# Sixteen gathered rows added on TensorE during each gate round of a product-key retrieval layer

## The chip, the cores and the metric

The kernel runs on one core of a Trainium2 chip. The metric is the device time of one execution in microseconds (us); smaller is better.

## The reference

One encoder layer over 512 tokens of width 1024, all in float32. The first half (a spatial-gating group and a retention group, an output projection and a layer norm) makes h. It is not touched here. The second half is the retrieval layer:

```python
q = (h @ w_q).reshape(b, s, 8, 2, 128)              # 8 heads, two half-queries
scores = einsum('bshpd,hpnd->bshpn', q, sub_keys)   # 128 keys for each half
top_s, top_i = top_k(scores, 16)
cand_s = top_s[..., 0, :, None] + top_s[..., 1, None, :]
best_s, best_pos = top_k(cand_s, 16)                # 16 of 256 pairs: one of 16384 experts each
gates = softmax(best_s)
act = gelu(einsum('td,ted->te', x, u_tab[idx]))     # 8 * 16 = 128 experts per token
ffn = einsum('te,ted->td', gates * act, v_tab[idx])
x = layer_norm(ALPHA * h + ffn)
```

## The kernel before

**Two ways to do the retrieval.** The 512 tokens are four tiles of 128. For the first two tiles (GATHERED = 2) the rows that each token chose are gathered one expert slot at a time: a row here is one slot for 128 tokens, 128 x 1024 float32 (512 KB), fetched by an indirect DMA that GpSimd issues. There are 2 tiles x 8 heads x 16 slots = 256 such rows (ROWS), each once from the u table and once from the v table. Sixteen rows with the same head and tile are a unit, u = n // 16. For the last two tiles (DENSE = 256 tokens) TensorE computes with all 16384 experts, in two rounds of 64 blocks of 128 experts.

**A round, on TensorE (the JOBS list of `static_jobs`, in order).** First 32 act jobs: each multiplies two u blocks of 512 KB with the tokens (L1064), and ScalarE puts the gelu of the result in X (L619). Then 32 gate jobs: they make, with one-hot float16 matrices, the gate value of each token and expert for 8 tokens at a time (L1271, 16 small matmuls). Then 64 expert jobs: X times one v block of 512 KB, summed in PSUM banks 0 to 3 (L1116, four 128x512 float32 matmuls a block, each of which shows as two MATMUL records in the trace). The u and v blocks come through a ring of 8 buffers that SyncE's queue fills as TensorE frees them (L443). The gate jobs take PSUM banks 4 to 7 in turn.

**The order of VectorE.** It is written out by hand in one loop over n from 0 to ROWS + LAG, with LAG = 32. Step n does `product_row(n)` (the dot product of u row n with h, L921) and `add_row(n - 32)` (the running sum takes v row n - 32 times its weight, L942). Ahead of the first row of each unit `weights(u)` forms the 16 weights from exponentials and gelus that ScalarE computes (L524, L539); those gelu jobs stand at chosen places among TensorE's act jobs in ScalarE's order (the dictionary `during`). `wgt` has two slots, used by units in turn. At n = 70 and n = 190 (ROUND_ROW) the loop does a whole gate round before it goes on:

```python
for g in range(first, first + PER_ROW):      # 32 groups
    gate_rows(r, g)                          # one-hots L958, L959, then L964; TensorE waits for s_oh
    if g:
        dense_weights(r, g - 1)              # X *= gates from PSUM, L988; frees the bank
```

`gate_rows` waits, ahead of L964, until TensorE has done the group before. TensorE's expert jobs of the round wait for the end of the loop (s_wgtd, L1035).

**The order of GpSimd.** One loop as well: `gather_u(n)`, then `gather_v(n - 32)`. Both have rings of 6 buffers: a u row waits until the dot product six rows back is done (L494), a v row until the sum has taken the row six back (L504). While VectorE is in a gate round nothing is added, and so no row is fetched.

After the last row VectorE does the layer norm of tile 1 and of the two dense tiles, and the results are stored. The norm of tile 0 stands at n = 160.

## Time and profile before

| | |
|---|---|
| runs, median (lowest to highest) | 1707.33 us (1702.99 to 1707.59), 3 runs |
| profiled execution, its own time | 1712.57 us |
| its span in the trace | 1710.8 us |
| TensorE busy | 1391.3 us, 81% |
| VectorE busy | 1207.0 us, 71% |
| GpSimd busy | 614.5 us, 36% |
| ScalarE busy | 175.1 us, 10% |
| moved by DMA | 444 MB, mean 260 GB/s |

The chain of work that ended last is 60% TensorE, 15% VectorE, 8% DMA and 10% "issue" (time in which an engine waited for nothing that the profile shows). A busy share is an average over very different stretches: a table of windows, one per stage, says more. The granted clock is a share of TensorE's full 2.4 GHz; 0.50 is 1.2 GHz.

### The profile page before, as it was taken

Reading aid. Unit: us, or ns where it says so; the run is one execution under the profiler, and the core shown is the slowest. Engines: PE = TensorE matmul, PEld = TensorE weight load, DVE = VectorE, ACT = ScalarE, POOL = GpSimd, SP = SyncE. Lnnn points to the kernel's source line nnn. Section 1 sums busy time; section 2 is a strip of 40 time slices with the busy share of each in tenths; the row PEclk is TensorE's granted clock in tenths of the full one; section 3 lists DMA queues with packets and bytes.
Section 4 is the critical chain, followed back from the end, with each engine's and each line's share of the span. In section 5 each row is a group of like instructions: output and inputs, shape, how many; then the busy total and the mean of one; then the engine's idle time right before and its main releaser. Section 6 shows DMA issues by size and latency. Waiting matters only on the chain.

```text
span 1710.8 us, 17254 instructions
## 1 busy us (share of the span) xinstructions
PE 1391.3 (81%) x5898; PEld 947.4 (55%) x5898; DVE 1207.0 (71%) x2526; ACT 175.1 (10%) x272; POOL 614.5 (36%) x548
## 2 busy tenths in 40 slices
PE   8999899999999786479999967558598469899900
PEld 6787566887777575344444555447477344344400
DVE  5753647788888926998677589781801999856798
ACT  3232001112010112000000000101002000000000
POOL 2342102323343601035464466360500026544671
PEclk9999999999999897579999987789899569899955
DMA  7220514658888964049999999895953029999993
GB/s 245 87 99 1 197 51 158 210 183 334 319 311 296 352 245 148 1 164 409 409 409 410 409 409 380 340 359 196 353 172 123 1 75 383 409 409 409 410 361 146
DMA packets 136710, 444.17 MB, mean 260 GB/s; under 512 B 13616, under 2 KB 26416, under 8 KB 136624
## 3 DMA queue, kind: packets, MB, share of 16 engines
q0 software_dynamic: 73728, 268.47, 40.7%
q1 hardware_dynamic: 62320, 173.56, 27.8%
q8 instruction: 47, 0.77, 0.2%
q10 hardware_dynamic: 576, 1.05, 0.2%
q14 instruction: 39, 0.32, 0.1%
HBM read 440.93 MB, written 2.10 MB: 259 GB/s over the span
## 4 chain that ended last, share of the span: by engine, by line
PE 60%; DVE 15%; issue 10%; DMA 8%; POOL 3%; DVEq 3%; ACT 1%; ACTq 0%; SPq 0%
PE ps L1064 37%; PE ps L1116 13%; DMA big<-in_peer_v_dram,idx 8%; PE ps L1081 6%; DVE ohi L964 3%; DVE pool_mem L988 3%; POOL big L504 2%; DVE y L959 2%; DVE y L942 2%; DVE big L921 1%; DVEq L960 1%; PE ps L1222 1%; PE ps L1249 1%; PE ps L1203 1%; DVE nw L664 1%
## 5 line engine op out<-in xcount | busy, mean ns | idle before, releaser
L494 POOL DMA_INDIRECT big<-in_peer_u_dram,idx x256 | 280.2, 1095 | 753.1 <-DVE dots L921 630.1
L942 DVE SCALAR_TENSOR_TENSOR y<-big,wgt,y 128x1024 f32<-128x1024 f32 x256 | 328.3, 1282 | 56.3 <-DMA big<-in_peer_v_dram,idx 47.0
L921 DVE CUSTOM_DVE_ANT_0 big<-big,xh 128x1024 f32<-128x1024 f32 x256 | 312.0, 1225 | 71.2 <-DMA big<-in_peer_u_dram,idx 43.6
L504 POOL DMA_INDIRECT big<-in_peer_v_dram,idx x256 | 273.4, 1068 | 172.1 <-DVE y L942 105.6
L1064 PE MATMUL ps<-xT,big 128*128 128x256 f32 x1024 | 248.0, 397 | 61.5 <-issue 59.2
L1064 PEld LDWEIGHTS ps<-xT,big 128*128 128x128 f32 x1024 | 197.1, 198 | 112.4 <-issue 86.1
L1116 PE MATMUL ps<-big,pool_mem 128*128 128x512 f32 x512 | 222.3, 592 | 0.0
L1116 PEld LDWEIGHTS ps<-big,pool_mem 128*128 128x128 f32 x512 | 97.3, 190 | 122.5 <-issue 122.5
L1064 PE MATMUL ps<-xT 128*128 128x256 f32 x512 | 126.0, 402 | 35.5 <-issue 34.3
L1271 PE MATMUL ps<-ohi,y 128*128 128x64 f16 x1024 | 73.8, 241 | 88.8 <-DVEq L969 88.6
L1064 PEld LDWEIGHTS ps<-xT 128*128 128x128 f32 x512 | 99.9, 200 | 61.6 <-issue 47.8
L1271 PEld LDWEIGHTS ps<-ohi,y 128*128 128x128 f16 x1024 | 64.7, 125 | 98.2 <-issue 98.2
L1116 PE MATMUL ps<-xT,pool_mem 128*128 128x512 f32 x256 | 112.5, 592 | 0.0
L964 DVE TENSOR_TENSOR ohi<-work,pieces 128x1024 f16<-128x1024 f16 x64 | 44.3, 692 | 85.6 <-PE ps L1271 80.6
L1064 PE MATMUL ps<-xT,pool_mem 128*128 128x256 f32 (+1 forms) x512 | 101.5, 357 | 1.8 <-ACTq L591 1.5
L619 ACT ACTIVATE pool_mem<-ps 128x512 f32<-128x512 f32 x64 | 38.2, 597 | 618.1 <-PE ps L1064 452.6
L1064 PEld LDWEIGHTS ps<-xT,pool_mem 128*128 128x128 f32 x512 | 87.3, 193 | 12.0 <-issue 2.4
L1081 PE MATMUL ps<-weight_parts,x_hi 128*128 128x512 f32 x320 | 82.8, 404 | 0.8 <-ACT weight_parts L520 0.8
L1116 PEld LDWEIGHTS ps<-xT,pool_mem 128*128 128x128 f32 x256 | 48.6, 190 | 61.2 <-issue 61.2
L378 POOL TENSOR_TENSOR weight_parts<-big,weight_parts 128x1024 fp32r<-128x1024 f32 x20 | 49.0, 2472 | 82.8 <-ACT weight_parts L520 82.8
L1064 PE MATMUL ps<-xT,wr 128*128 128x256 f32 x256 | 60.3, 390 | 13.4 <-issue 13.4
L1116 PE MATMUL ps<-wr,pool_mem 128*128 128x512 f32 x128 | 64.5, 642 | 7.3 <-issue 5.7
(194 smaller groups left out, 1430.5 us busy)
## 6 DMA issues: line engine op xcount, KB each, us to landing
big<-u_blocks_dram SPq DMA_DIRECT2D x64, 512.0 KB
big<-in_peer_v_dram SPq DMA_DIRECT2D x64, 512.0 KB
xT<-u_blocks_dram SPq DMA_DIRECT2D x32, 512.0 KB
xT<-in_peer_v_dram SPq DMA_DIRECT2D x32, 512.0 KB
big<-in_w_in_dram SPq DMA_DIRECT2D x24, 512.0 KB, 5.8
pool_mem<-in_peer_w_q_dram SPq DMA_DIRECT2D x12, 1024.0 KB
wr<-u_blocks_dram SPq DMA_DIRECT2D x16, 512.0 KB
y<-u_blocks_dram SPq DMA_DIRECT2D x16, 512.0 KB
```

What stands on the lines that cost most here:

```text
L378: return engine.tensor_tensor(w_lo(g)[:, ks, :], w_full(g)[:, ks, :], w_hi(g)[:, ks, :].bitcast(f32), ALU.subtract)
L494: nc.gpsimd.indirect_dma_start(urow[n % RING], None, peer_u2, bass.IndirectOffsetOnAxis(ap=idx[:, u, e:e + 1], axis=0)).then_inc(s_u[n % R ...
L504: nc.gpsimd.indirect_dma_start(vrow[n % RING], None, peer_v2, bass.IndirectOffsetOnAxis(ap=idx[:, u, e:e + 1], axis=0)).then_inc(s_v[n % R ...
L619: A.activation(X[:, i:i + 2, :], bank.rearrange("p (i n) -> p i n", i=2), ACT.Gelu).then_inc(free[b], 1)
L921: V.tensor_tensor_reduce(out=urow[n % RING], in0=urow[n % RING], in1=xh[:, u // PH * D:(u // PH + 1) * D], scale=1.0, scalar=0.0, op0=ALU. ...
L942: V.scalar_tensor_tensor(acc_rows[t], vrow[n % RING], wgt[:, u % 2, e:e + 1], acc_rows[t], ALU.mult, ALU.add).then_inc(s_vadd, 1)
L964: V.tensor_tensor(ohi[:].rearrange("p q c n t -> p q c (n t)"), eqi.rearrange("p q n t -> p q (n t)").unsqueeze(2).broadcast_to([P, 2, PIE ...
L988: V.scalar_tensor_tensor(x3, ps[:, b, :].rearrange("p (t i) -> p i t", t=8), 1.0 / GATE_SCALE, x3, ALU.mult, ALU.mult).then_inc(free[b], 1)
L1064: last = T.matmul(dst, lhs(i), rhs(i), start=(i == 0), stop=(i == n - 1))
L1081: last = T.matmul(dst, *((a, b_) if x_left else (b_, a)), start=(n == 0 and k == 0), stop=(n == 2 and k == KC - 1))
L1116: last = T.matmul(acc[a][:, half * 512:(half + 1) * 512], X[:, i, a * P:(a + 1) * P], rows_v[:, half * 512:(half + 1) * 512], start=(r == ...
L1271: last = T.matmul(bank[:, t * HALF:(t + 1) * HALF], ohj[:, g % 2, t // 4, :, t % 4], ohi[:, t // 4, c, :, t % 4], start=(c == 0), stop=(c ...
```

## The change

In each round 16 rows (ADDED_BY_PE: 38 to 53 in round 0, 158 to 173 in round 1; they are the next that VectorE would add after the round) are added by TensorE. After each second gate job it multiplies the diagonal matrix of the row's weights with the v row, 128x128 times two halves of 128x512, float32, and sums all 16 rows in banks 6 and 7. ScalarE makes the diagonals (identity times the weight of each token), into two buffers. VectorE forms the weights ahead of the round and adds the two banks to the running sum behind it. GpSimd issues 16 v gathers (44 to 59, 164 to 179) ahead of `gather_u(76)` and `gather_u(196)`; they wait for rows that TensorE has added. Gate jobs now alternate between banks 4 and 5. The gelu of unit 10 moves ahead, into the act jobs of round 1.

```diff
+PE_ROWS = 16
+ADDED_BY_PE = [[r0 - LAG + k for k in range(PE_ROWS)] for r0 in ROUND_ROW]
@@ static_jobs
-    during = {(0, 2): 0, (0, 9): 1, (0, 20): 2, (0, 30): 3, (1, 0): 7, (1, 8): 8, (1, 17): 9}
+    during = {(0, 2): 0, (0, 9): 1, (0, 20): 2, (0, 30): 3, (1, 0): 7, (1, 8): 8, (1, 17): 9, (1, 28): 10}
+        add("vsum", r, 0, by="dve")
+        add("vsum", r, 1, by="dve")
         for n in range(GROUPS):
+            if n % 2 == 1:
+                jobs.append(("diag", (r, n // 2), None))
             add("gate", r, n, by="dve")
-        for u in range(4, 7) if r == 0 else range(10, GUNITS):
+        for u in range(4, 7) if r == 0 else range(11, GUNITS):
             jobs.append(("gelu", (u,), None))
+        elif kind == "gate":
+            b = 4 + arg[1] % 2
+        elif kind == "vsum":
+            b = 6 + arg[1]
@@ GpSimd
-                if n >= RING:
-                    pool.wait_ge(s_vadd, n - RING + 1)
+                if n >= RING and n - RING in ADDED_BY_PE[0] + ADDED_BY_PE[1]:
+                    pool.wait_ge(s_padd, pe_added_before(n - RING + 1))
+                elif n >= RING:
+                    pool.wait_ge(s_vadd, dve_added_before(n - RING + 1))
...
             for n in range(ROWS + LAG):
+                for r0 in ROUND_ROW:
+                    if n == r0 + RING:
+                        for row in range(n - LAG, n - LAG + PE_ROWS):
+                            gather_v(row)
                 if n < ROWS:
                     gather_u(n)
-                if n >= LAG:
+                if n >= LAG and not any(0 <= n - r0 - RING < PE_ROWS for r0 in ROUND_ROW):
                     gather_v(n - LAG)
@@ ScalarE
+                if kind == "diag":
+                    r, k = arg
+                    row = ADDED_BY_PE[r][k]
+                    u, e = divmod(row, TOPK)
+                    if k == 0:
+                        act.wait_ge(s_wpe, r + 1)
+                    if r or k >= 2:
+                        act.wait_ge(s_padd, r * PE_ROWS + k - 1)
+                    A.activation(diag[:, k % 2, :], ident[:], ACT.Copy, scale=wgt[:, u % 2, e:e + 1]
+                                 ).then_inc(s_diag, 1)
+                    continue
@@ VectorE
-                if e == 0:
+                if e == 0 and u * TOPK not in ADDED_BY_PE[0] + ADDED_BY_PE[1]:
                     weights(u)
...
+            def add_sums(r):
+                z = acc_rows[ADDED_BY_PE[r][0] // (PH * TOPK)]
+                for half in range(2):
+                    b, used_ = BANK["vsum", r, half]
+                    dve.wait_ge(full[b], used_ + 1)
+                    c = slice(half * 512, (half + 1) * 512)
+                    V.tensor_tensor(z[:, c], ps[:, b, :], z[:, c], ALU.add).then_inc(free[b], 1)
+                fence()
...
+                    if n == ROUND_ROW[r]:
+                        for row in ADDED_BY_PE[r]:
+                            if row % TOPK == 0:
+                                weights(row // TOPK)
+                        fence().then_inc(s_wpe, 1)
...
                             fence().then_inc(s_wgtd, 1)
+                            add_sums(r)
                 if n < ROWS:
                     product_row(n)
-                if n >= LAG:
+                if n >= LAG and n - LAG not in ADDED_BY_PE[0] + ADDED_BY_PE[1]:
                     add_row(n - LAG)
@@ TensorE, behind a gate job
+                if kind == "gate" and arg[1] % 2 == 1:
+                    r, k = arg[0], arg[1] // 2
+                    row = ADDED_BY_PE[r][k]
+                    pe.wait_ge(s_v[row % RING], 16 * (1 + row // RING))
+                    pe.wait_ge(s_diag, r * PE_ROWS + k + 1)
+                    for half in range(2):
+                        last = T.matmul(ps[:, 6 + half, :], diag[:, k % 2, :],
+                                        vrow[row % RING][:, half * 512:(half + 1) * 512],
+                                        start=(k == 0), stop=(k == PE_ROWS - 1))
+                        if k == PE_ROWS - 1:
+                            last.then_inc(full[6 + half], 1)
+                    T.drain().then_inc(s_padd, 1)
```

## Rows read from the trace of the kernel before

**Rows 1.** The page, the span in 40 equal slices (43 us each).

```profile
PEclk9999999999999897579999987789899569899955
DMA  7220514658888964049999999895953029999993
```

**Rows 2.** Windows, one per stage: length, then busy time of each engine, clock, DMA, GB/s.

```profile
core 0: us, PE busy (x) PEld busy (x) DVE busy (x) ACT busy (x) POOL busy (x), PEclk, DMA share, GB/s
661.50:746.90 85.40, 37.84 (x519) 33.04 (x518) 75.33 (x131) 4.67 (x9) 0.00 (x0) 0.53 0.02 7
746.90:969.50 222.60, 222.56 (x513) 98.45 (x514) 167.08 (x288) 6.58 (x11) 120.25 (x114) 0.99 1.01 399
969.50:1240.00 270.50, 181.96 (x721) 143.90 (x719) 197.75 (x367) 22.68 (x37) 132.28 (x127) 0.84 0.90 343
1240.00:1317.80 77.80, 73.26 (x304) 58.25 (x304) 0.00 (x0) 5.54 (x10) 0.00 (x0) 0.95 0.47 157
1317.80:1397.60 79.80, 36.88 (x512) 32.30 (x512) 71.56 (x123) 6.59 (x10) 0.00 (x0) 0.53 0.02 7
1397.60:1629.40 231.80, 225.68 (x512) 98.77 (x512) 174.78 (x272) 12.73 (x20) 129.63 (x123) 0.97 1.00 394
1629.40:1683.80 54.40, 0.00 (x0) 0.00 (x0) 48.45 (x45) 0.22 (x1) 36.91 (x30) 0.53 0.92 338
```

**Rows 3.** The chain that ended last, expert stage and a stall of the act jobs: start, length.

```profile
746.94 222.59 PE ps L1116 x512
...
1070.65 18.84 issue
```

**Rows 4.** Timeline of VectorE and TensorE over one group of gate round 0.

```profile
693.56 0.69 DVE L964 TENSOR_TENSOR ohi<-work,pieces 128x1024 f16<-128x1024 f16 x1
694.37 0.69 DVE L988 SCALAR_TENSOR_TENSOR pool_mem<-ps,pool_mem 128x512 f32<-128x512 f32 x1
...
694.42 1.15 PE L1271 MATMUL ps<-ohi,y 128*128 128x64 f16 x16 [1.35 <-DVEq L969]
694.98 0.41 DVE L958 TENSOR_TENSOR work<-selT,grid 128x512 f16<-128x512 f16 x1
695.31 0.68 DVE L959 TENSOR_TENSOR y<-selT,grid 128x1024 f16<-128x1024 f16 x1
696.07 0.69 DVE L964 TENSOR_TENSOR ohi<-work,pieces 128x1024 f16<-128x1024 f16 x1
```

**Rows 5.** The page, costliest groups: one v row added, one v row's gather issued.

```profile
L942 DVE SCALAR_TENSOR_TENSOR y<-big,wgt,y 128x1024 f32<-128x1024 f32 x256 | 328.3, 1282 | 56.3 <-DMA big<-in_peer_v_dram,idx 47.0
L504 POOL DMA_INDIRECT big<-in_peer_v_dram,idx x256 | 273.4, 1068 | 172.1 <-DVE y L942 105.6
```

**Rows 6.** Waits of VectorE in the act stage of round 1: total us, times, longest.

```profile
DVE rsum L927 <- ACT best L524: 45.5, 2, 37.3
```

**Rows 7.** Lines of VectorE from 1629.4 to 1683.8 us: count, busy, mean ns, idle before.

```profile
L942 DVE SCALAR_TENSOR_TENSOR y<-big,wgt,y 128x1024 f32<-128x1024 f32 x35 | 44.9, 1284 | 5.3 <-DMA big<-in_peer_v_dram,idx 2.9
```

**Rows 8.** Timeline of TensorE: the first matmuls of the expert stage, and two act jobs.

```profile
746.94 6.29 PE L1116 MATMUL ps<-wr,pool_mem 128*128 128x512 f32 x8 [0.83 <-DVEq L1035]
...
977.05 7.49 PE L1064 MATMUL ps<-xT 128*128 128x256 f32 x32 [0.26 <-issue]
984.79 7.49 PE L1064 MATMUL ps<-xT,big 128*128 128x256 f32 x32 [0.26 <-issue]
```

**Rows 9.** Lines of ScalarE from 661 to 664 us: a copy of 128x128.

```profile
L520 ACT ACTIVATE work<-ps 128x128 f32<-128x128 f32 x2 | 0.5, 272 | 0.0
```

**Rows 10.** Windows around the changes of TensorE's clock, columns as in rows 2.

```profile
1317.70:1322.20 4.50, 2.31 (x32) 2.00 (x32) 2.88 (x5) 4.34 (x7) 0.00 (x0) 1.00 0.35 117
1322.20:1397.60 75.40, 34.57 (x480) 30.30 (x480) 68.68 (x119) 2.35 (x4) 0.00 (x0) 0.50 0.00 1
746.90:752.20 5.30, 5.26 (x6) 2.19 (x7) 4.91 (x7) 0.00 (x0) 3.07 (x3) 0.50 0.21 44
752.20:757.40 5.20, 5.20 (x14) 2.31 (x13) 4.94 (x7) 0.00 (x0) 3.98 (x5) 1.00 0.93 336
```

More of the change, by code:

```diff
@@ L23, with pe_added_before, dve_added_before @@
 LAG = 2 * TOPK
+PE_ROWS = 16
 ROUND_ROW = (70, 190)
 PER_ROW = 32
+ADDED_BY_PE = [[r0 - LAG + k for k in range(PE_ROWS)] for r0 in ROUND_ROW]
+def pe_added_before(n):
+    return sum(row < n for rows in ADDED_BY_PE for row in rows)
+def dve_added_before(n):
+    return n - pe_added_before(n)
 def chosen_before(n):
@@ L173, in static_jobs @@
     for i, (kind, arg, by) in enumerate(jobs):
-        if kind in ("split", "norm", "scale", "gelu", "gates", "expert"):
+        if kind in ("split", "norm", "scale", "gelu", "gates", "expert", "diag"):
             placed.append((kind, arg, by, None, None))
@@ L299, in layer @@
         ident = sb("ident", [P, P])
+        diag = sb("diag", [P, 2, P])
         iota = sb("iota", [P, NK])
@@ L366, in layer @@
         s_vdone = sem("experts_added")
+        s_wpe, s_diag, s_padd = sem("weights_for_diagonals"), sem("diagonal_ready"), sem("vrows_added_by_pe")
         s_ln2, s_out = sem("output_ready"), sem("output_stored")
@@ L1103, in _ @@
             for kind, arg, by, b, n in JOBS:
-                if kind in ("split", "norm", "scale", "gelu", "gates"):
+                if kind in ("split", "norm", "scale", "gelu", "gates", "diag"):
                     continue
@@ L1122, in _ @@
                     pe.wait_ge(free[b], n)
+                if kind == "vsum":
+                    continue
                 bank = ps[:, b, :]
```

## The prediction

> **What bounds the kernel now.** I read the 40 slices first [rows 1]: DMA runs at its limit in two long stretches and stands at 0 in two short ones, which are also the two where TensorE's clock is low. Those are the gate rounds. Then the windows by stage [rows 2]. Gate round 0 (661.5 to 746.9) moves nothing, and VectorE is busy 75.3 of 85.4 us. In the expert stage (222.6 us) TensorE is busy without a break and is the bound; DMA is full at 399 GB/s, and what TensorE's v blocks leave goes to the gathers. In the act stage of round 1 (969.5 to 1317.8, 348 us) an act job takes 7.75 us where nothing stops it [rows 8], so 32 take 248: the other 100 us are stalls, all while gathers run (the longest is 18.8 us [rows 3]). From 1240 VectorE has no work and TensorE none of these stalls. Round 1 is like round 0. After it DMA is full at 394 GB/s again, and at the end, from 1629.4, VectorE alone is left, adding its last 35 rows in 54.4 us [rows 2, 7]. So a gathered row costs time twice: in the act stage, through TensorE, and behind round 1, directly; in the two rounds it would cost DMA nothing.
>
> **What the change takes away.** 32 of 256 `add_row` leave VectorE, 16 ahead of each of the two bound stretches, and the 32 v gathers that refill the ring run in the rounds. Per row that is 1.28 us of VectorE [rows 5], and 512 KB at 399 GB/s, 1.31 us of a full DMA [rows 2]. The two are nearly equal, so it matters little which of them is the limit.
> - Behind round 0: the expert stage stays TensorE's 222.6 us, but VectorE ends it some 8 steps further on. It has 16 rows less to gather in the act stage. The time is the stalls' time as long as DMA is the cause: 16 x 1.28 = **-20.5 us**. Bounds: 0, if VectorE then only waits longer for the gelu of units 8 and 9, for which it already waits 45.5 us [rows 6]; -30, if the stalls, 100 us for some 126 gathers, shrink with the stretch in which they can happen. I take 20.5, because the gelus that it waits for come from the same act jobs and so move ahead with them.
> - Behind round 1: DMA full, then the tail. 16 x 1.28 = 20.5 by VectorE, 16 x 54.4/35 = 24.9 by the tail's pace; I take **-22**. TensorE's experts end 54 us ahead of the last add, so they stay hidden.
>
> **What it adds in the rounds.** Now a group takes 2.51 us, all of it VectorE's (L964 at 693.56, the next at 696.07), and TensorE's 16 small matmuls end at 695.57, 0.50 us before L964 needs them [rows 4]. Put L964 of an odd group at 0: TensorE has the gate job from 0.86 to 2.01. Then come two matmuls of 128x512, four records. A record takes 222.59 / 512 = 0.435 us at full clock [rows 3], so 1.74 us; at half clock 6 records fill 5.3 us [rows 10], so 3.5 us. For the waits, the weight load and the drain I take 0.2 us: nothing to 0.3, by the 0.26 us between act jobs, which also have a drain [rows 8]. The next gate job of 1.15 us follows, and the L964 after it is due at 5.02.
> - Full clock: 2.01 + 1.94 + 1.15 = 5.10, so 0.1 us late, with the hand-over 0.15. Times 32 pairs: **+5** (bounds 0 and 8).
> - Half clock: 2.01 + 3.7 + 1.15 = 6.86, 1.85 us late for each pair.
>
> Which clock holds is the open term. In the old rounds it is 0.50: at the start of round 1 it is 1.00 while TensorE is busy 2.31 of 4.5 us, and then 0.50 for 75 us at 34.57 of 75.4, 46% busy, with gaps of 1.35 us [rows 4, 10]. At the start of the expert stage 5.3 us of unbroken matmuls bring 1.00 back [rows 10]. With the change a pair of groups has 1.15 + 1.74 + 1.15 = 4.04 us of work in some 5.2 us at full clock, 78%, its longest gap 0.9 us; at half clock it is 5.8 in 6.9, 84%, in one unbroken run. That is nearer to the dense stretches than to the old rounds, so the likeliest case is the full clock for most pairs, but the small matmuls may count for less than their busy time, and 0.9 us is a gap as well. The Trainium skill (TensorE: Matmul & The Clock Gate, "What's actually happening") says that low clock is the default and activity releases it. By that alone the sum is the full-clock one.
>
> The rest is small. The diagonal is a 128x128 ScalarE copy, 0.27 us [rows 9], one for each 5 us, made one ahead: hidden; if not, 0.3 us a pair. The v row is in the ring six ahead (30 us), and GpSimd, idle in the rounds, issues one in 1.07 us [rows 5]: hidden. `gather_u(76)` and `gather_u(196)` stand behind 16 v gathers in GpSimd's queue, but need VectorE's first dot product after the round anyway. The gelus of units 4 to 6 and 11 wait on ScalarE behind the diagonals; they are due 24 rows or more later. The gelu of unit 10 hides between act jobs, some 23 us ahead of the round. Two PSUM banks instead of four for the gates suffice, since L988 frees a bank two groups ahead. On the path: `weights(3)` ahead of round 0, a bit under one L988 (0.69 us [rows 4]), **+0.6**. The 16th pair of matmuls ends 1.94 us behind the last gate job, where the experts used to start after 0.83 [rows 8], so **+1.1** in round 0; in round 1 it is VectorE that waits for it and then adds two banks, each like L988, **+2.5**. Against that the experts of round 0 start at full clock: 8 records took 6.29 us instead of 3.48 [rows 8], **-2.8**.
>
> Sum: -20.5 - 22 + 5 + 0.6 + 1.1 + 2.5 - 2.8 = -36.1. The profiled execution took 1712.6, so 1676.5; it lies 5.2 above the median of the runs, so **1671 us**.
>
> **The rivals.**
> - **The clock goes on falling (slower).** Place: the 32 pairs. Each pair at half clock costs 1.85 instead of 0.15 us, and each round then ends with a slow pair, and the experts start slow: 4.6 us more in round 0 and 1.8 in round 1. From (36.1 - 6.4) / 1.7 = 17 or 18 slow pairs on, the gain is gone. If 26 of 32 are slow: -42.5 + 49 + 0.6 + 2.9 + 4.3 = +14, **1721 us**. For it: the old rounds, 46% busy, stayed at 0.50 for 75 us at a time [rows 10], and the small matmuls alone fill one stretch of 3.2 us in each pair. Against it: the numbers above. The Trainium skill (same page, "A second HAM failure mode: psum-queue depth-cycling") describes this: short idle gaps between groups of matmuls make the clock go to and fro, and throughput pays for each change. The trace shows the falling half of it, a loss with gaps of 1.35 us. Chance 0.25.
> - **The act stage gives nothing back.** VectorE reaches units 8 and 9 sooner and waits for their gelu, 45.5 us becoming 65 [rows 6], and TensorE's stalls stay. Against it: a stall needs a full DMA, and there is less to move. -36 + 20 = -16, **1691 us**. Chance 0.15.
> - **The stalls shrink more than the DMA time does**, by 30 us or more, **1660 us** or less. Chance 0.05.
> - **No difference**: gathers made in the rounds slow VectorE's 80 us down, or the rows run late for their slots, and the gain goes there, **1707 us**. Nothing in the trace shows a gather beside L964. Chance 0.05.
>
> The forecast has the remaining 0.50. For the range I go down to 1656 (the -30 of the middle, or the 24.9 of the tail with no delay in the rounds) and up to 1722, which takes in the slow-clock case at 26 of 32 pairs; all 32 slow would be 1732. The likeliest case by itself is 1660 to 1684. A measurement of this kernel tells 0.3%, about 5 us, from no change. Faster: 0.50 + 0.15 + 0.05 = 0.70; within 0.3%: 0.06, the last case and a piece of the first rival; slower: 0.24.
>
> **What would show it.** In the profile after: (1) clock in the windows of the rounds near 1.00, and their length 85 to 90 us instead of 85.4 and 79.8 (near 110 would be the first rival); (2) the L1271 job behind a pair of matmuls starts 1.9 us behind the one before it, not 3.7; (3) DMA moves about 8 MB in each round; (4) from the first expert to the end of the act jobs about 550 us instead of 571, with fewer stalls; equal length and a longer wait for ScalarE's exponentials would be the second rival; (5) from the first expert of round 1 to the last add 265 us instead of 286. The forecast is wrong if the rounds grow by over 15 us each, or if (4) does not shrink.

## The result and the profile after

The changed kernel takes 1718.5 us (median of 42 runs), the kernel before 1704.3 us in the same comparison: ratio 1.0079, 95% interval 1.0050 to 1.0108. It is **slower**, by 0.8%, where the prediction said 1671 us and faster. Ratios leave out the runs that lie over 1.5% above the fastest of their kernel; both profiled executions are among these here, and so is one of 5169.6 us, which no trace explains. The profiled execution took 1732.0 us of its own (span 1729.8), against 1712.6 (1710.8): 19 us more, 55 us away from the -36.1 of the sum.

The page of the changed kernel, to be laid beside [rows 1]: the span in 40 slices of 43 us.

```profile
PEclk9999999999999898779999999879898779965998
DMA  6220524658888964229999999995943229999990
```

DMA has work in both rounds now, and is at 9 in one run of slices behind each. The clock row has mostly 7s in the rounds, where the old one had 5 to 7, and a new dip (65) close to the end. Windows by stage, columns as in [rows 2]: gate round 0, experts, act stage of round 1, gate round 1, from the first expert to the last add, and two stretches behind it.

```profile
668.31:777.50 109.19, 90.76 (x576) 50.33 (x576) 73.60 (x127) 8.62 (x18) 14.15 (x16) 0.74 0.25 73
777.50:999.50 222.00, 220.07 (x512) 97.37 (x513) 170.59 (x329) 6.58 (x11) 121.58 (x110) 1.00 1.00 395
999.50:1316.20 316.70, 244.64 (x1025) 194.62 (x1023) 174.74 (x312) 31.43 (x52) 120.47 (x115) 0.91 0.82 310
1316.20:1425.90 109.70, 91.32 (x577) 50.21 (x577) 72.51 (x125) 9.72 (x21) 14.05 (x15) 0.75 0.26 77
1425.90:1687.00 261.10, 217.04 (x459) 91.07 (x460) 201.17 (x299) 12.94 (x21) 147.84 (x137) 0.86 0.99 390
1687.00:1710.30 23.30, 23.29 (x55) 10.03 (x53) 6.07 (x17) 0.00 (x0) 0.00 (x0) 1.00 0.06 23
1710.30:1729.80 19.50, 0.00 (x0) 0.00 (x0) 14.72 (x38) 0.00 (x0) 0.00 (x0) 0.63 0.14 54
```

Counted from the first gate job to the first expert (not with the rest of VectorE's preparation that the windows of [rows 2] hold), by the starts and ends in the two timelines, the span comes apart so (us):

| stage | before | after | difference |
|---|---|---|---|
| up to the first gate job | 666.8 | 668.3 | +1.5 |
| gate round 0 | 80.1 | 109.2 | +29.1 |
| experts of round 0 | 222.6 | 222.2 | -0.4 |
| act stage of round 1 | 348.3 | 316.6 | -31.7 |
| gate round 1 | 79.8 | 109.5 | +29.7 |
| first expert to last add | 286.1 | 261.1 | -25.0 |
| behind the last add | 27.0 | 42.8 | +15.8 |

Both stages that were to gain are shorter, by somewhat more than forecast. The rounds took 59 us more, where 5 were put down for the late gate jobs. And at the end TensorE's experts, which used to end 55 us ahead of the last add, end 23 us behind it.

**Inside a round.** Timeline of the changed kernel, a pair of groups of round 0, to be laid beside [rows 4].

```profile
670.37 1.16 PE L1328 MATMUL ps<-ohi,y 128*128 128x64 f16 x16 [0.91 <-DVEq L1008]
...
671.35 3.44 PE L1338 MATMUL ps<-big,diag 128*128 128x512 f32 x4
...
675.02 1.15 PE L1328 MATMUL ps<-ohi,y 128*128 128x64 f16 x16 [0.23 <-issue]
...
676.21 0.69 DVE L1003 TENSOR_TENSOR ohi<-work,pieces 128x1024 f16<-128x1024 f16 x1 [1.68 <-PE ps L1328]
...
678.05 3.50 PE L1338 MATMUL ps<-big,diag 128*128 128x512 f32 x4
```

The four records of a row take 3.44 us, the next gate job starts behind them, and VectorE's L1003 waits 1.68 us for it. The next pair begins 6.7 us after this one (678.05 behind 671.35), near the 6.86 us that the prediction worked out for half clock. All 32 pairs are like this one: their bursts of four records take 3.4 to 3.6 us each, in both rounds. Windows of the same pairs, a burst of 128x512 matmuls and the small gate matmuls in turn:

```profile
671.35:674.80 3.45, 3.44 (x7) 1.13 (x5) 2.98 (x6) 0.00 (x0) 0.00 (x0) 0.57 0.00 0
674.80:678.05 3.25, 2.13 (x32) 2.01 (x33) 1.73 (x4) 0.40 (x1) 0.94 (x1) 0.96 0.39 92
678.05:681.55 3.50, 3.50 (x8) 1.15 (x5) 2.90 (x5) 0.00 (x0) 0.00 (x0) 0.55 0.16 64
681.55:684.83 3.28, 2.14 (x33) 2.02 (x33) 1.74 (x4) 0.40 (x1) 0.94 (x1) 0.96 0.37 92
```

The granted clock is not low in the round, and not high: it goes to and fro once in each pair, and the wrong way round. It is at 0.5 (1.2 GHz) in the bursts, whose length depends on it, and at 1.0 (2.4 GHz) while the gate matmuls run, which take 1.15 us at either ([rows 4] has them at 0.50). It has fallen behind each stretch of gate matmuls, and has risen behind each burst. So a mean clock of 0.74 costs as much as 0.50 would. The Trainium skill (TensorE: Matmul & The Clock Gate, "A second HAM failure mode: psum-queue depth-cycling") describes a clock that goes to and fro where TensorE idles briefly between groups of matmuls. The trace agrees in the to and fro, with idle gaps of 0.2 and 0.9 us in a pair; that it can lock onto the order of the work in this way is this trace's.

**At the end.** Windows of the changed kernel in the last stage:

```profile
1450.00:1525.00 75.00, 72.41 (x169) 31.69 (x167) 62.63 (x109) 6.36 (x10) 47.64 (x47) 1.00 1.01 397
1525.00:1600.00 75.00, 34.59 (x40) 10.88 (x41) 65.18 (x83) 3.18 (x5) 56.24 (x53) 0.57 1.03 409
```

In the second one TensorE runs 40 records where it ran 169. Its timeline there has mostly one record at a time, with 1 to 2.5 us of nothing between:

```profile
1523.84 0.62 PE L1171 MATMUL ps<-xT,pool_mem 128*128 128x512 f32 x1 [2.04 <-issue]
1525.97 1.01 PE L1171 MATMUL ps<-big,pool_mem 128*128 128x512 f32 x1 [1.51 <-issue]
1528.79 1.01 PE L1171 MATMUL ps<-big,pool_mem 128*128 128x512 f32 x1 [1.81 <-issue]
```

DMA queues from 1525 to 1600, packets, MB and share; q0 carries the gathers, q1 the blocks of TensorE:

```profile
q0 software_dynamic: 7703, 28.05, 93.8%
q1 hardware_dynamic: 720, 2.62, 8.8%
```

The gathers have nearly the whole of DMA, and the blocks 2.6 MB in 75 us. A TensorE that is not held up uses 64 blocks of 512 KB in 222 us [rows 3], 11 MB in 75.

It would be natural to say that the blocks come late, but they don't. SyncE asks for a block as soon as TensorE has used the one eight before it. In this stretch it asked at 1521.74 and then not before 1543.50:

```profile
1521.74 0.33 SPq L465 DMA_DIRECT2D big<-in_peer_v_dram  x1
1543.50 0.33 SPq L465 DMA_DIRECT2D wr<-in_peer_v_dram  x1
```

The last packet of the first of these two ended at 1527.5, and from 1529 to 1543 the gathers' queue is the only one that carries anything, while the ring of 8 blocks is full:

```profile
q0 software_dynamic: 1575, 5.74, 102.7%
```

The gaps also lie in the wrong place for late blocks. TensorE can wait for a block only ahead of the first of its eight records, but of the 43.6 us in gaps over 0.3 us, 38.4 (26 gaps of 30) lie between two records of one block. So few blocks were loaded because TensorE used few. The trace names nothing that it waited for ("issue").

What VectorE waits for at the end (waits of VectorE, total us, times, longest):

```profile
DVE xh L1106 <- PEq L1352: 16.3, 1, 16.3
```

### The profile page after: what moved, and what is told of

The parts are those of the page before. It is cut to its first block, busy times and chain, and to the rows that moved or that the text cites. A ratio compares the mean times of both kernels' runs of the same rounds, so it can differ in the third digit from the quotient of the medians.

```text
span 1729.8 us, 17553 instructions
## 1 busy us (share of the span) xinstructions
PE 1503.1 (87%) x6026; PEld 978.8 (57%) x6026; DVE 1167.7 (68%) x2498; ACT 187.8 (11%) x304; POOL 613.5 (35%) x548
## 4 chain that ended last, share of the span: by engine, by line
PE 69%; issue 18%; PEld 6%; DVE 5%; DVEq 1%; ACT 1%; PEldq 0%; DMA 0%; POOL 0%; ACTq 0%; SPq 0%
PE ps L1119 36%; PE ps L1171 13%; PE ps L1338 6%; PE ps L1136 6%; PEld ps L1171 6%; PE ps L1328 4%; DVE ohi L1003 1%; PE ps L1279 1%; PE ps L1306 1%; PE ps L1260 1%; PE ps L1234 1%; DVE nw L703 1%; PEldq L1352 0%; DVE nw L697 0%; DVEq L714 0%
## 5 line engine op out<-in xcount | busy, mean ns | idle before, releaser
L516 POOL DMA_INDIRECT big<-in_peer_u_dram,idx x256 | 290.2, 1134 | 481.4 <-DVE dots L960 352.7
L528 POOL DMA_INDIRECT big<-in_peer_v_dram,idx x256 | 262.4, 1025 | 441.6 <-PEq L1343 284.7
L981 DVE SCALAR_TENSOR_TENSOR y<-big,wgt,y 128x1024 f32<-128x1024 f32 x224 | 287.3, 1283 | 57.9 <-DMA big<-in_peer_v_dram,idx 54.1
L1171 PE MATMUL ps<-big,pool_mem 128*128 128x512 f32 x512 | 235.3, 611 | 30.1 <-issue 30.0
L1119 PE MATMUL ps<-xT 128*128 128x256 f32 x512 | 118.5, 384 | 7.7 <-issue 6.5
L1338 PE MATMUL ps<-big,diag 128*128 128x512 f32 x128 | 114.0, 1045 | 0.0
L1328 PEld LDWEIGHTS ps<-ohi,y 128*128 128x128 f16 x1024 | 64.4, 118 | 87.5 <-issue 87.5
L1119 PEld LDWEIGHTS ps<-xT 128*128 128x128 f32 x512 | 94.6, 190 | 31.6 <-issue 20.0
L1003 DVE TENSOR_TENSOR ohi<-work,pieces 128x1024 f16<-128x1024 f16 x64 | 44.3, 692 | 76.6 <-PE ps L1328 74.2
L1119 PEld LDWEIGHTS ps<-xT,pool_mem 128*128 128x128 f32 x512 | 87.3, 193 | 12.0 <-issue 2.4
```

The lines of the kernel that those rows point to most:

```text
L516: nc.gpsimd.indirect_dma_start(urow[n % RING], None, peer_u2, bass.IndirectOffsetOnAxis(ap=idx[:, u, e:e + 1], axis=0)).then_inc(s_u[n % R ...
L528: nc.gpsimd.indirect_dma_start(vrow[n % RING], None, peer_v2, bass.IndirectOffsetOnAxis(ap=idx[:, u, e:e + 1], axis=0)).then_inc(s_v[n % R ...
L981: V.scalar_tensor_tensor(acc_rows[t], vrow[n % RING], wgt[:, u % 2, e:e + 1], acc_rows[t], ALU.mult, ALU.add).then_inc(s_vadd, 1)
L1003: V.tensor_tensor(ohi[:].rearrange("p q c n t -> p q c (n t)"), eqi.rearrange("p q n t -> p q (n t)").unsqueeze(2).broadcast_to([P, 2, PIE ...
L1119: last = T.matmul(dst, lhs(i), rhs(i), start=(i == 0), stop=(i == n - 1))
L1171: last = T.matmul(acc[a][:, half * 512:(half + 1) * 512], X[:, i, a * P:(a + 1) * P], rows_v[:, half * 512:(half + 1) * 512], start=(r == ...
```

## The experiments

Every ratio is to the kernel before on the same chip, whose median there lies between 1681 and 1708 us; medians of different chips are not compared. "Round 0 / 1" are from first gate job to first expert; "end" is the stretch behind the last add; all stages are of the profiled execution.

| kernel | median us | ratio (95%) | round 0 / 1 | act stage | last stage | end |
|---|---|---|---|---|---|---|
| b1_before | 1707.3 | one run | 80.1 / 79.9 | 339.3 | 285.7 | 27.0 |
| b2_after | 1716.7 | one run | 109.0 / 107.2 | 316.6 | 265.8 | 26.7 |
| e1_split | 1669.1 | 0.9873 (0.9826-0.9920) | 81.0 / 79.8 | 321.4 | 260.5 | 42.0 |
| e2_narrow | 1668.5 | 0.9864 (0.9801-0.9927) | 79.9 / 79.7 | 318.2 | 261.7 | 43.3 |
| e3_round0 | 1713.4 | 1.0136 (1.0073-1.0199) | 109.1 / 79.8 | 321.6 | 287.1 | 27.1 |
| e4_round1 | 1687.6 | 0.9964 (0.9909-1.0019) | 80.1 / 87.3 | 311.2 | 268.7 | 27.0 |
| f3_uneven | 1669.0 | 0.9788 (0.9735-0.9842) | 82.6 / 81.3 | 321.5 | 264.3 | 26.8 |
| e5_pace_last | 1660.7 | 0.9875 (0.9852-0.9898) | 80.3 / 79.9 | 314.5 | 266.7 | 26.7 |
| e6_pace_mid | 1609.2 | 0.9585 (0.9550-0.9620) | 80.3 / 79.8 | 265.4 | 262.9 | 26.7 |
| e7_pace_both | 1611.7 | 0.9579 (0.9543-0.9615) | 80.3 / 79.8 | 267.2 | 266.9 | 26.7 |
| f1_before_paced | 1628.7 | 0.9536 (0.9489-0.9584) | 80.1 / 79.8 | 265.4 | 285.2 | 27.0 |
| f2_after_paced | 1650.0 | 0.9657 (0.9603-0.9710) | 109.9 / 88.7 | 265.5 | 265.8 | 26.8 |
| f4_warm6 | 1660.3 | 0.9759 (0.9603-0.9915) | 109.8 / 108.5 | 263.8 | 268.3 | 26.7 |
| f4_warm3 | 1647.8 | 0.9662 (0.9465-0.9858) | 89.2 / 87.1 | 262.8 | 268.1 | 26.8 |
| f5_mixed | 1644.8 | 0.9697 (0.9607-0.9788) | 98.9 / 97.0 | 265.6 | 266.9 | 26.7 |
| g1_before_paced | 1625.5 | 0.9540 (0.9504-0.9576) | 80.1 / 80.9 | 254.7 | 286.2 | 27.0 |
| g2_split_paced | 1617.9 | 0.9467 (0.9435-0.9499) | 80.3 / 79.8 | 265.9 | 259.0 | 44.6 |

### The rounds: is it the clock?

**e1_split.** The same work, one half of a row behind each gate job instead of a whole row behind each second one.

```diff
-                if kind == "gate" and arg[1] % 2 == 1:
-                    r, k = arg[0], arg[1] // 2
+                if kind == "gate":
+                    r, k, half = arg[0], arg[1] // 2, arg[1] % 2
...
-                    for half in range(2):
-                        last = T.matmul(ps[:, 6 + half, :], diag[:, k % 2, :],
...
+                    last = T.matmul(ps[:, 6 + half, :], diag[:, k % 2, :],
```

> The same 32 rows, but each gate job is followed by one half of a row (one 128x512 float32 matmul, two records) instead of every second one by a whole row. Theory A (what lengthened the rounds is that the clock is at 1.2 GHz whenever the diagonal matmuls run: 3.5 us a row instead of 1.7): with work spread evenly TensorE has 1.15 + 0.87 us in every 2.5 us group, the clock stays at 1.00 and a group stays 2.5 us: rounds of 81 to 86 us instead of 115 and 110, total 50 to 60 us below the changed kernel, about 0.97 to 0.98 of the kernel before. Rival B (the clock falls whatever the order): 1.15 + 1.75 + 0.25 = 3.15 us a group, rounds of 101 to 104 us, total 1700, within 0.5% of before. Rival C (the hand-overs, diagonal, drain and slot, take the time, not the matmuls): pairs of groups stay at 6.8 us, no change.

**e2_narrow.** Whole rows, but the matmuls through the diagonals cover 16 columns of each half; the kernel leaves out the other 496.

```diff
-                        last = T.matmul(ps[:, 6 + half, :], diag[:, k % 2, :],
-                                        vrow[row % RING][:, half * 512:(half + 1) * 512],
+                        last = T.matmul(ps[:, 6 + half, 0:16], diag[:, k % 2, :],
+                                        vrow[row % RING][:, half * 512:half * 512 + 16],
```

> The diagonal matmuls take 16 columns instead of 512 (the other 496 columns of each half are left out, so the sums of the 32 rows are not formed); every wait, diagonal, gather and hand-over of the change stays. Theory A: the rounds are back at 82 to 84 us, the clock in them at 0.50 again, total about 60 us below the changed kernel, near 0.975 of before. Rival C (hand-overs): pairs of groups still 6 us or more and the total near that of the changed kernel.

Windows of round 0, first e1_split:

```profile
668.30:749.30 81.00, 67.80 (x576) 41.04 (x577) 73.11 (x126) 8.59 (x18) 14.40 (x16) 0.96 0.32 98
```

and e2_narrow:

```profile
670.90:750.80 79.90, 50.09 (x577) 46.55 (x577) 72.98 (x126) 8.59 (x18) 14.30 (x16) 0.50 0.33 100
```

Both rounds are back at 80 us. e2_narrow shows that nothing but the length of the large matmuls costs anything: the gathers, the diagonals, the drains, two banks instead of four for the gates are all in it. e1_split shows that the whole of the large matmuls also fits, with the clock at 0.96. TensorE is busy 67.80 of 81.0 us in it, 84%, and 90.76 of 109.19 us, 83%, in the changed kernel's round, so the busy share of a round does not tell its clock.

**e3_round0 and e4_round1.** The change made for one round alone; the other is as before.

```diff
-ADDED_BY_PE = [[r0 - LAG + k for k in range(PE_ROWS)] for r0 in ROUND_ROW]
+ACTIVE = (0,)
+ADDED_BY_PE = [[r0 - LAG + k for k in range(PE_ROWS)] if r in ACTIVE else []
+               for r, r0 in enumerate(ROUND_ROW)]
```

> Rows are added by TensorE in round 0 alone. If the loss and the gain are both local: round 0 115 us (+30), the act stage of round 1 some 20 to 32 us shorter than 348, everything from round 1 on as before (80, 286 and 27 us): total within 0.3% of before, 1.000. If the shorter act stage in the changed kernel was chance: +30 us, 1.017.

> Rows are added by TensorE in round 1 alone. Stages up to round 1 as before (1318 us), round 1 110 us (+30), from the first expert to the last add 261 us instead of 286 (-25). If TensorE's experts end last as in the changed kernel (starved of blocks while VectorE goes at full pace), another +16: total +20 us, 1.012. If that was a feature of one execution only: +5 us, 1.003.

e3_round0 has the slow round (109.1 us). Its ratio of 1.0136 is 23 us (12 to 34), and its round alone costs 29, so by the times its 16 rows give back only some 6 us in the act stage (-5 to 17): nearer to the expectation in which the shorter act stage of the profile is chance. e4_round1 runs the identical order of work in its round and takes 87.3 us: in its timeline the row's records take 1.95 us and the pairs 5.2, and only 3 of the 16 bursts take over 3 us.

```profile
1312.66 1.95 PE L1342 MATMUL ps<-big,diag 128*128 128x512 f32 x4
1314.85 1.16 PE L1332 MATMUL ps<-ohi,y 128*128 128x64 f16 x16 [0.23 <-issue]
1316.91 1.16 PE L1332 MATMUL ps<-ohi,y 128*128 128x64 f16 x16 [0.91 <-DVEq L1011]
1317.90 1.95 PE L1342 MATMUL ps<-big,diag 128*128 128x512 f32 x4
```

```profile
1282.20:1369.50 87.30, 69.02 (x576) 43.10 (x576) 72.32 (x125) 9.66 (x21) 15.64 (x15) 0.94 0.32 97
```

(window of that round). This is the full-clock case of the prediction, of the size that it gave, 85 to 90 us. Its ten times lie in two groups, 1667 to 1689 and 1711 to 1732 us, but the kernel before spreads over 1675 to 1717 us on the same chip, so the times alone show no rhythm; the profiles do. One order of work has **two rhythms**, pairs of 5.2 us and pairs of 6.8 us.

**b1_before and b2_after.** Both kernels again, for a second profile.

> The kernel before, once more, for a second profile. If the stalls of the act stage of round 1 (348 us of which 100 are stalls) are set by the kernel's order, the stage takes 340 to 355 us again; if they are a matter of chance, it takes 310 to 340, and then 10 to 30 us of the 31.7 us by which the act stage of the changed kernel was shorter are not the change's. The rounds should be 85 and 80 us again, and the last stage 286.

> The changed kernel once more, for a second profile. If the clock that falls in every pair belongs to the order of the work, both rounds take 105 to 110 us again and every pair 6.8 us; if it depends on how the chip meets it, one round or a part of one runs pairs of 5.2 us, as in e4_round1, and the kernel's lowest time, 1698 us of 42 runs, comes from there. The last stage should again be TensorE's: 284 us of experts, ending about 23 us behind the last add.

The rounds came out at 109.0 and 107.2. The act stage of the kernel before takes 339.3 here and 348.3 in the first profile; 9 us of the table's 31.7 are no more than two executions of one kernel differ by. They may differ by more: b1_before's 1707 us are set against 1677 to 1687 us for the seven other runs of the kernel before on that chip, of which there is no profile. And in b2_after TensorE's experts end 8 us ahead of the last add, so the +15.8 at the end is in some executions only. The last stage is longer there, 265.8 us instead of 261.1, and both together come to 292.5 us instead of 303.9 (before: 313.1).

**f3_uneven.** The row cut in 256 columns behind the even gate job and 768 behind the odd one.

```diff
+                    for c0, c1 in (((0, 256),), ((256, 512), (512, 1024)))[odd]:
```

> The kernel of e1_split with the row cut unevenly: a quarter of it (256 columns) behind the even gate job, three quarters (768 columns) behind the odd one. TensorE's work of a pair of groups is the same in all three. Theory A (the clock is lost through the long alternation of small and large matmuls; the cut decides): the odd burst takes 1.3 us at full and 2.6 us at half clock; if the clock falls in a part of the pairs the rounds take 85 to 100 us, between e1_split's 80 and the changed kernel's 109, and the kernel 5 to 40 us more than e1_split. Rival B (any cut that gives each gate job a piece keeps the clock): clock 0.96 to 1.00 in the rounds, 80 to 83 us each, time within 6 us of e1_split.

Rounds of 82.6 and 81.3 us, clock 0.94 and 0.98, ratio 0.9788: Rival B of its expectation, nearly. Both cuts that were tried give each gate job a piece, and both keep the clock.

**f2_after_paced, f4_warm6, f4_warm3, f5_mixed.** f2_after_paced is the changed kernel with the paced gathers described below, which take the noise of the other stages away. The f4 kernels add matmuls on constants ahead of round 0's first gate job, where TensorE stands idle 4.8 us; their sums are overwritten:

```diff
                 if kind == "vsum":
+                    if arg == (0, 1):
+                        for k in range(6):
+                            T.matmul(ps[:, b, :].rearrange("p (c n) -> p c n", c=4), ident[:],
+                                     iota[:].unsqueeze(1).broadcast_to([P, 4, NK]), start=True, stop=True)
                     continue
```

and f5_mixed cuts every fourth row in halves as e1_split does:

```diff
+                whole = kind == "gate" and arg[1] // 2 % 4 != 0
+                if kind == "gate" and (arg[1] % 2 == 1 or not whole):
```

> The changed kernel, whole rows behind every second gate job, with the pacing of e7_pace_both in both stages. Theory A (what is left between it and e7_pace_both is the clock in the rounds and nothing else): rounds of 104 to 110 us each where the clock falls for every burst of 128x512 matmuls, everything else as in e7_pace_both (act stage 262 to 270, last stage 263 to 270, TensorE ahead of the last add), so 1611 + 45 to 60 = 1656 to 1671 us, ratio 0.983 to 0.993. If one of the rounds keeps its clock, as in e4_round1, 22 us less. Rival B (the whole rows delay more than the rounds): above 1680 us.

> The kernel of f2_after_paced with 6 matmuls of 128x512 on constants (12 records, 5.2 us) ahead of round 0's first gate job, where TensorE otherwise stands idle for some 5 us. Their sums are overwritten. Theory A (which of the two rhythms a round falls into is decided by how TensorE enters it, and the rhythm then keeps itself): round 0 can come out at 87 to 95 us instead of 110, or at 110 again if the entry happens to meet the falling clock; round 1 is left as it was, 87 to 110. Rival B (round 0 is slow for a reason that lies inside the round): 108 to 111 us whatever is ahead of it.

> As f4_warm6 with 3 matmuls (2.6 us) directly behind the last transposes, so that some 2.5 us of idle time are left ahead of the first gate job. Theory A (entry decides): round 0 between 87 and 110 us, and not necessarily what f4_warm6 gives. Rival B: 108 to 111 us in both.

> The kernel of f2_after_paced with every fourth row cut in two halves, one behind each gate job of its pair, as in e1_split; the other 12 rows of a round stay whole. No work is added. Theory A (the slow rhythm keeps itself going and a break ends it): behind a cut pair the following whole pairs run at full clock at least in part, rounds of 84 to 98 us, the kernel 1615 to 1640 us. Rival B (each whole burst pulls the clock down by itself): 12 of 16 pairs slow, rounds of 102 to 105 us, the kernel 1650 us or more.

Windows of the two rounds, f2_after_paced:

```profile
671.50:781.40 109.90, 91.44 (x576) 50.09 (x577) 73.69 (x127) 8.63 (x18) 14.20 (x16) 0.74 0.25 72
1266.90:1355.60 88.70, 70.47 (x576) 43.43 (x577) 72.53 (x125) 9.58 (x21) 15.63 (x15) 0.92 0.33 96
```

and f4_warm3:

```profile
668.20:757.40 89.20, 70.73 (x577) 43.53 (x577) 73.64 (x127) 8.64 (x18) 15.67 (x16) 0.90 0.31 89
1241.50:1328.60 87.10, 68.83 (x577) 42.91 (x577) 72.56 (x125) 9.57 (x21) 15.75 (x15) 0.94 0.33 98
```

Both rhythms stand in one kernel, f2_after_paced, in its two rounds. Round 0 was slow in all four profiles that enter and run it as the change does (the changed kernel twice, e3_round0, f2_after_paced); with 3 matmuls ahead it took the fast rhythm (89.2), with 6 the slow one (109.8). So round 0 need not be slow, and a start at full clock is not what helps: f4_warm6 has 1.00 up to its first burst. Each of the two has one profile, so whether the added matmuls or chance made the difference stays open. The three times of f4_warm3, 1625, 1648 and 1669 us, at mean clocks of 0.959, 0.946 and 0.934, are 22 us apart, the price of one slow round (109 less 87), so each of its rounds may fall into either rhythm; only the first of the three has a profile.

The first pairs do not settle it either. In b2_after's round 1 the first burst takes 1.9 us and the other 15 take 3.3 to 3.6; in f4_warm3's round 0 the first two are slow (3.7 and 3.3) and then 12 of 14 fast. f5_mixed, with 12 of 16 bursts of a round left whole, takes 98.9 and 97.0 us, between its two theories. Of the 24 whole bursts of its two rounds 19 are slow, and the 5 fast ones all stand directly behind a cut pair: a break frees one pair, and the next is slow again. That a rhythm keeps itself going fits most of this; what decides where the clock falls within a pair no run shows.

### The middle and the end: is it the pace of the gathers?

**e5_pace_last, e6_pace_mid, e7_pace_both.** e1_split, with one wait more in GpSimd's queue: a u gather is not issued before TensorE has used as many blocks as its own pace gives by then. LAST alone is set in e5_pace_last (from step 206 on), MIDDLE alone in e6_pace_mid (steps 86 to 189), both in e7_pace_both.

```diff
+            def paced(n):
+                blocks = 0
+                if MIDDLE and 86 <= n < 135:
+                    blocks = HALF + (21 + 4.06 * (n - 86)) / 3.45
+                elif MIDDLE and 135 <= n < ROUND_ROW[1]:
+                    blocks = 2 * HALF + (n - 135) * 4.2 / 3.87
+                elif LAST and n >= 206:
+                    blocks = 3 * HALF + min(60, (21 + 4.06 * (n - 206)) / 3.45)
+                return int(blocks) - 2
...
+                if n >= RING and paced(n - RING) > 0:
+                    pool.wait_ge(s_blkd, paced(n - RING))
```

> The kernel of e1_split (half a row behind each gate job) plus one wait in GpSimd's queue: from step 206 on a u gather is issued only when TensorE has used as many v blocks as it should have by then at its own pace of 3.45 us a block. Theory A (in the last stage the gathers of u and v rows at VectorE's full pace take the DMA engines, TensorE's blocks come late and TensorE ends last, 22 us behind the last add): TensorE's experts of round 1 take 222 to 235 us instead of 283, they end ahead of the last add, from the first expert to the last add 262 to 270 us, the stretch behind the last add 27 us instead of 42; the kernel is 10 to 15 us below e1_split, ratio to the kernel before about 0.978. Rival B (TensorE is slow there for a reason of its own, not for the gathers): its experts still take 275 us or more, and the pacing only makes VectorE later; ratio 0.99 or above.

> The kernel of e1_split plus the same kind of wait in the middle: steps 86 to 189 of VectorE are paced by TensorE's blocks in the experts of round 0 and in the act stage behind them. Theory A (the stalls of the act stage, 100 us in the kernel before and some 70 in e1_split, come from gathers at full pace that keep the blocks from TensorE): the act stage of round 1 takes 255 to 275 us instead of 321, and the kernel is 45 to 60 us below e1_split. Rival B (what the act stage waits for is not set by the gathers, or VectorE with its gathers held back is itself late for round 1): the act stage stays at 310 us or more, or VectorE's step 190 comes behind TensorE's act jobs and the time is that of e1_split or above.

> e5_pace_last and e6_pace_mid together. Theory A of both: the two gains add, act stage 255 to 275 us and last stage as in e5, 55 to 75 us below e1_split. Rival: rows held back in the middle have to be made up for behind round 1, so the last stage is longer by what the middle is shorter, and the whole is within 10 us of e5_pace_last.

In e5_pace_last the experts take 225.2 us instead of e1_split's 283.0, and end 41 us ahead of the last add; the add itself comes 6 us later, the end is 15 us shorter. Theory A held in its stages, and for most of its gain; the ratio (0.9875) does not differ from e1_split's (0.9873), which was taken on another chip, so the gain in time is shown by the profiles only. e6_pace_mid held in full: the act stage takes 265.4 us and the kernel 0.9585. e7_pace_both is no better than e6_pace_mid, in whose profile TensorE's experts end 2 us ahead of the last add without the second wait.

**f1_before_paced.** The kernel before, without anything of the change, with the same kind of wait (4.2 us a step from 76 to 189).

> The kernel before, without the change, with GpSimd's u gathers of VectorE's steps 76 to 189 paced by TensorE's used blocks, at 4.2 us a step, the rate that the DMA engines can give beside the blocks. Theory A (the 100 us of stalls in the act stage come from the gathers' pace, whoever adds the rows, so most of what the pacing gave in e6_pace_mid has nothing to do with the change): act stage 275 to 295 us instead of 340 to 348, the rounds 80 us, the last stage 286, the kernel 45 to 70 us below the kernel before, ratio 0.96 to 0.973. Rival B (pacing gives something only where 16 rows have been taken from the stage): with all the rows left, VectorE is late at step 190 by what the pacing saves, ratio 0.99 or more.

Window of its act stage of round 1:

```profile
967.80:1233.20 265.40, 240.93 (x1025) 191.91 (x1024) 199.68 (x367) 28.27 (x47) 154.77 (x132) 0.98 1.01 393
```

It moves 104 MB (265.4 us at 393 GB/s). By the windows of [rows 2] the old stage moves 105 MB (270.5 at 343 and 77.8 at 157 GB/s): the same bytes. Before, gathers at full pace came first, TensorE was held up, and then it worked alone with DMA half idle. Now both run beside each other for the whole stage, 74 to 83 us shorter than in the two profiles of the kernel before, with all 16 rows still in it.

**g1_before_paced and g2_split_paced.** f1_before_paced and e6_pace_mid again, together on one chip.

> The kernel of f1_before_paced again, on one chip with g2_split_paced. By its profile's stages (act stage 265, last stage 285 us): 20 us above g2_split_paced.

> The kernel of e6_pace_mid again, on one chip with g1_before_paced. Theory A: with the stalls gone the 16 rows of the first round bring nothing more (the act stage is 265 us in both), the 16 of the second round bring the last stage's 22 us, so it is 15 to 25 us below g1_before_paced, ratio of the two some 0.987. Rival B (the two ratios measured so far, 0.9536 and 0.9585, are both right): within 8 us of it, or above.

1625.5 against 1617.9 us, ratios 0.9540 and 0.9467, whose intervals don't meet. The second round's rows shorten the last stage (286.2 to 259.0), but TensorE's experts end last again (end of 44.6 us instead of 27.0) and the act stage is no shorter with 16 rows less (265.9; 254.7 with them). The change, made in halves, is then worth 8 us, not the 15 to 25 expected. The two kernels have different paces (the formulas above, 4.2 us a step in g1_before_paced), and neither was tuned, so 8 us is what it is worth with these. This is the best kernel measured on that chip: 5.3% below the kernel before.

## Why the prediction was wrong

Against its own sum (us, profile to profile):

| step | predicted | came | by |
|---|---|---|---|
| ahead of the first gate job (`weights(3)`) | +0.6 | +1.5 | not told from chance |
| rounds, late gate jobs and the 16th pair (5 + 1.1) | +6.1 | +58.8 | the clock |
| experts of round 0 start at full clock | -2.8 | -0.4 | the clock |
| act stage of round 1 | -20.5 | -31.7 | in good part chance (e3_round0) |
| first expert of round 1 to last add (-22 + 2.5) | -19.5 | -25.0 | 16 rows less |
| experts stay hidden | 0 | +15.8 | a held-up TensorE |

**The step that failed** is "the likeliest case is the full clock for most pairs". Its two prices were right: 1.85 us late per pair at half clock gives 16 x 1.85 = 29.6 us a round (29.1 and 29.7 came; the gate job behind a burst starts 3.7 us after it, not 1.9), and 0.15 at full clock with 3 slow pairs gives 80 + 2.0 + 5.5 = 87.5 us (e4_round1's round is 87.3). Those 29 us a round are over the 15 us that the prediction named as its sign of being wrong. That the profiled execution took the 1732 us that were given for all 32 pairs slow is in part luck: that figure was for the median (1737 us on the scale of the profile), and the act stage came out 11 us and the last stage 6 us shorter, the end 16 us longer than in the sum. The choice between the two prices rested on busy share, gaps and how near the new round stood to a dense stretch. That the share does not tell the clock, e1_split and the changed kernel show: they are at 84 and 83%, one at clock 0.96 and one at 0.74. The prediction asked whether the clock would be high or low for a round; the question was where within a pair it would be low, for only the 128x512 matmuls feel it. So the first rival was the outcome, with 0.25 against 0.50, and its mechanism, a clock that goes on falling, was only half of it: the clock comes back each time behind a burst, when only the gate matmuls are left to run.

**The second step that failed** is "TensorE's experts end 54 us ahead of the last add, so they stay hidden". With gathers at full pace (q0 at 93.8% between 1525 and 1600) TensorE goes from record to record with long gaps, and its experts take 284 us instead of 231. e5_pace_last shows that the pace of the gathers is the cause, by holding them back (225 us of experts instead of 283). It is not by late blocks, as shown above, and by what it is stays open. That VectorE, with 16 rows less to add, brings the gathers to that pace is argued. It does not always come to this: in b2_after the experts take 258 us, and in e4_round1, with the same 16 rows less behind its round, 220.

**The middle.** "The time is the stalls' time as long as DMA is the cause" was right that the gathers cause the stalls, and wrong on the price. Sixteen rows less are 16 x 1.28 us only if the stage is set by how many rows must be moved. f1_before_paced and g1_before_paced have all rows and 265 and 255 us: the stage was set by the pace at which the gathers came. How they stop TensorE stays open. The second rival says that "a stall needs a full DMA", but a full DMA is not enough: TensorE works without a break at 399 GB/s in the experts of round 0 [rows 2], and f1_before_paced moves 393 GB/s. Nor are blocks late here. The stall of 18.84 us [rows 3] runs from 1070.65 to 1089.49; SyncE's issues around it, DMA from 1072 to 1089, and SyncE's waits from 969 to 1240 (kernel before):

```profile
1065.22 0.33 SPq L443 DMA_DIRECT2D wr<-u_blocks_dram  x1
1089.30 0.33 SPq L443 DMA_DIRECT2D y<-u_blocks_dram  x1
q0 software_dynamic: 1911, 6.96, 102.6%
SPq L443 <- PEq L1257: 218.8, 41, 23.7
```

Every block that had been asked for was there, the gathers had DMA to themselves, and it was SyncE that waited for TensorE (L1257 reports a block as used), 218.8 us of 271. That report itself came 18.6 us behind the last matmul of its block.

Of the -31.7, part is the difference between executions of one kernel (339 and 348 us before; 311 in e4_round1, whose middle has none of the change). The profiles with the 16 rows moved lie between 314 and 322, those without at 311, 339 and 348, and e3_round0's times leave some 6 us for it, so how much of it is the change's stays open, and whether any. The second rival saw VectorE's wait for ScalarE's exponentials growing: it went from 45.5 us [rows 6] to 92.3 us, and the stage came out shorter all the same. Waits of VectorE in that stage, changed kernel:

```profile
DVE rsum L966 <- ACT best L552: 92.3, 2, 59.3
DVE ohi L1003 <- PE ps L1328: 17.5, 1, 17.5
```

VectorE waited longer there, and less for the gate of round 1 behind it.

**What held.** The last stage, -25.0 for -19.5; where TensorE is not held up it is nearer still (265.8 us in b2_after, 266.7 in e5_pace_last, so -20.3 and -19.4). The diagonals, the two gate banks and the gathers in the rounds are hidden (e2_narrow, 79.9 and 79.7 us a round). DMA moves 8.0 MB in round 0 (73 GB/s for 109.2 us), as forecast. Where the rounds before are at full clock, the experts take 220.0 us instead of 222.6 (e1_split 220.6, e5_pace_last 220.0), near the -2.8.

## What to carry to other kernels

Where an edit puts long matmuls between short ones that wait for another engine, don't ask what clock the mix would have, but where in each period the clock falls; price both cases, and cut the long work so that each short job has a piece of it, for e1_split gave back 58 of the 59 us (81.0 and 79.8 us a round) with the same matmuls. Where an engine stops while another's gathers fill DMA, don't take for granted that its own loads are late: look at which side waits (the loading queue for the engine, or the engine for the loads), at what each queue carries during the stop, and at whether the gap stands ahead of new data or in the middle of data that is there. A stage whose bytes at full DMA speed would take much less than it takes (105 MB in 348 us here) wants its transfers spread, and one wait in the issuing queue gave more (ratio 0.9536 and 0.9540 by itself) than the whole change, even made in halves (0.9873).

## What the runs showed of the chip

- TensorE's granted clock can fall and rise within each pair of 6.8 us for a whole round, at 0.55 in the bursts of 128x512 and 0.96 in the gate matmuls. The same instructions can as well run in pairs of 5.2 us with the clock at 0.94 in the mean. Both rhythms were met in one kernel (f2_after_paced, rounds of 109.9 and 88.7 us).
- 16 matmuls of 128x64 in fp16 take 1.15 us at clock 0.5 and at 1.0; 4 records of 128x512 in float32 1.95 us at 1.0 and 3.44 at 0.5.
- With the gathers' queue at 93.8 to 102.7% of DMA TensorE stopped for up to 18.8 us at a time, or ahead of nearly every record, though in the stops shown above all its blocks were loaded and their queue was empty. With the gathers held back the two queues had 66.4% and 36.2% (e5_pace_last, 1450 to 1550 us) of a DMA just as full (409 GB/s), and the gaps over 0.3 us in the experts of round 1 came to 3.2 us instead of 43.6. What TensorE waited for stays open: not for blocks; for its own instructions is possible and untested. In the changed kernel it ended when the gathers of u did (the last one issued at 1594, TensorE without gaps from 1602 on), with gathers of v still running.
